# Sliding-window attention with queries on the partitions, a softmax maximum and turned probabilities

**Trace summary.** How to read it: one execution, slowest core, us unless ns; L and a number is a source line. 1 busy time by engine, 2 the same in 40 slices (tenths; PEclk the granted TensorE clock), 3 DMA queues, 4 the chain that set the end, 5 groups by cost and what they waited for, 6 DMA issues and landing times.

```text
span 2653.9 us, 44821 instructions; the slowest of 8 cores (2636.4 to 2653.9 us)
## 1 busy us (share of the span) xinstructions
PE 2458.6 (93%) x12944; PEld 1152.9 (43%) x12944; DVE 1593.9 (60%) x2284; ACT 1384.3 (52%) x2706; POOL 984.6 (37%) x1106
## 2 busy tenths in 40 slices
PE   2788999999999999999999999999999999999997
PEld 0333444444444444454454444544544544544543
DVE  6554858575767666547548448347456465465473
ACT  2444545554555454545547537546556466465462
POOL 2442727262636352322215316215324333243151
PEclk7898999999999999999999999999999999999999
DMA  9999958685867766326335335236245245253352
GB/s 225 155 217 241 203 176 206 177 210 169 204 188 197 198 168 217 124 76 240 111 115 178 117 131 205 79 138 213 76 150 193 86 143 187 76 193 117 112 181 97
DMA packets 63019, 430.58 MB, mean 162 GB/s; under 512 B 6976, under 2 KB 6976, under 8 KB 24768
## 3 DMA queue, kind: packets, MB, share of 16 engines
q1 hardware_dynamic: 50544, 325.47, 37.4%
q0 software_dynamic: 6192, 41.42, 11.7%
q10 hardware_dynamic: 6048, 60.82, 6.3%
HBM read 418.25 MB, written 73.40 MB: 185 GB/s over the span
## 4 chain that ended last, share of the span: by engine, by line
PE 78%; DMA 9%; ACT 8%; issue 4%; DVE 2%; ACTq 0%; POOL 0%; SPq 0%; DVEq 0%; POOLq 0%
PE ps L298 39%; PE ps L336 18%; PE ps L419 5%; DMA wslot<-wbf 5%; PE ps L444 4%; PE ps L492 4%; DMA wslot<-wall 3%; PE ps L281 2%; ACT win L648 2%; ACT win L657 1%; PE ps L391 1%; PE ps L460 1%; PE ps L452 1%; ACT sq L557 1%; ACT ta L605 1%
## 5 line engine op out<-in xcount | busy, mean ns | idle before, releaser
L298 PE MATMUL ps<-hn,wslot 128*128 128x512 bf16 x5632 | 1241.3, 382 | 62.0 <-DMA wslot<-wall 23.4
L805 DVE SCALAR_TENSOR_TENSOR ta<-ps,par_s,ta 128x511 f32<-128x511 f32 (+1 forms) x1408 | 961.8, 742 | 292.1 <-ACT ulast L610 251.9
L298 PEld LDWEIGHTS ps<-hn,wslot 128*128 128x128 bf16 x5632 | 553.1, 98 | 744.0 <-issue 95.3
L605 ACT ACTIVATE ta<-ps,par_s 128x512 f32<-128x512 f32 x704 | 543.3, 777 | 498.1 <-PE ps L298 497.4
L336 PE MATMUL ps<-actb,wslot 128*128 128x512 bf16 x2816 | 674.8, 387 | 3.2 <-DMA wslot<-wall 2.7
L980 POOL TENSOR_TENSOR actb<-ta 128x512 bf16<-128x512 f32 x352 | 452.2, 1285 | 423.1 <-ACT ta L589 417.9
L336 PEld LDWEIGHTS ps<-actb,wslot 128*128 128x128 bf16 x2816 | 269.5, 99 | 339.5 <-issue 54.7
L970 POOL TENSOR_TENSOR ta<-ta,corr 128x4 f32<-128x4 f32 x308 | 101.4, 329 | 743.5 <-DVE ta L805 742.6
L557 ACT ACTIVATE sq<-h 128x512 bf16<-128x512 f32 x320 | 189.0, 623 | 258.9 <-PE ps L281 118.4
L1066 POOL TENSOR_TENSOR win<-win,etab_s 128x512 bf16<-128x512 f32 x120 | 139.0, 1158 | 338.9 <-ACT win L648 338.9
L589 ACT ACTIVATE ta<-ta 128x512 f32<-128x512 f32 x352 | 223.7, 635 | 56.4 <-POOL ta L970 49.3
(11 more groups left out here) (77 smaller groups left out, 1393.1 us busy)
## 6 DMA issues: line engine op xcount, KB each, us to landing
wslot<-wbf SPq DMA_DIRECT2D x205, 1024.0 KB, 6.0
wslot<-wbf SPq DMA_DIRECT2D x120, 704.0 KB, 4.3
wbf<-wall POOLq DMA_DIRECT2D x21, 1024.0 KB, 17.9
hmid<-h ACTq DMA_DIRECT2D x8, 2048.0 KB, 9.5
h<-hmid ACTq DMA_DIRECT2D x16, 1024.0 KB, 8.7
out<-h ACTq DMA_DIRECT2D x8, 2048.0 KB, 9.5
wslot<-wall POOLq DMA_DIRECT2D x11, 1024.0 KB, 29.0
wbf<-wslot SPq DMA_DIRECT2D x11, 1024.0 KB, 16.6
```

Of the source, the lines that this page charges most:

```text
L298: mm = pe.matmul(ps[ch % 6][:, :], wslot[s][:, kc * 512 + sub * 128: kc * 512 + sub * 128 + 128], hn[:, kc, :], start=(kc == 0), stop=(kc ...
L605: act.activation(out=TA[k % 4][:, ag, :], in_=ps[ch % 6][:, :], func=AF.Identity, bias=pc(cb_col(l, jj, ag)), scale=pc(cw_col(l, 2, jj, ag ...
L805: dve.scalar_tensor_tensor(out=TA[k % 4][:, ag, sh:512], in0=ps[ch % 6][:, 0:512 - sh], scalar=pc(cw_col(l, tap, jj, ag)), in1=TA[k % 4][: ...
```

**Old kernel.**

| what | value |
|---|---|
| time, median of 3 runs | 2650.93 us (2650.65 to 2651.7) |
| the profiled execution's own time, and its span | 2654.97 us, 2653.9 us |
| PE busy | 2458.6 us (93%) |
| DVE, ACT, POOL busy | 1593.9, 1384.3, 984.6 us |
| chain that ended last | PE 78%, DMA 9%, ACT 8%, issue 4%, DVE 2% |
| L605 and L805, per instruction (convolution taps) | ACT 777 ns, DVE 742 ns |
| L557 ACT square, 512 columns | 623 ns |
| L1066 POOL mask, 512 columns | 1158 ns |
| L336 PE, output projection, 2816 products | 674.8 us |

**Computes.**

```python
    qkv = h @ w_qkv + b_qkv
...
    kb, vb = band(k), band(v)          # the block of 128 before, and the block itself
    scores = jnp.einsum('bnqkgd,bnskd->bnkgqs', q, kb).astype(jnp.float32) * (HEAD_DIM ** -0.5)
...
    scores = jnp.where(mask[None, :, None, None], scores + bias, -jnp.inf)
    m = jnp.maximum(jnp.max(scores, axis=-1, keepdims=True), sink)
    p = jnp.exp(scores - m)
    denom = jnp.sum(p, axis=-1, keepdims=True) + jnp.exp(sink - m)
    probs = (p / denom).astype(v.dtype)
    o = jnp.einsum('bnkgqs,bnskd->bnqkgd', probs, vb).reshape(B, S, N_HEADS * HEAD_DIM)
    return o @ w_o
```

**Change tried.** A unit of work is now a block of 128 queries for 4 heads, 16 units a window. The scores have the queries on the partitions and 256 keys along the row. VectorE adds the biased distance table (float32, with 1e30 where masked) to the negated scores and takes the minimum of the row, in which the sink's negated value stands as column 257. ScalarE applies the exp with that minimum as its bias, one instruction per head, and writes the row sum with it. VectorE takes the reciprocal, GpSimd multiplies by it and writes bfloat16, TensorE turns the 8 blocks of 128 x 128 into one PSUM bank, ScalarE copies that bank, and TensorE multiplies with the values stationary (64 columns, no padding). The result lies in `hn` and not in `mx`. The window runs in 19 stages; keys come before queries, the query, value and norm products are spread over the first stages, and the output projection starts in stage 7. The tables' loads and the removed functions are left out below.

```diff
+UNIT_HEADS = [HEADS[4 * cp + 2 * ci + hh] for cp in range(4) for hh in range(2) for ci in range(2)]
...
+        SC = [WIN[0][k].reshape([128, 1056])[:, 0:1028].rearrange("p (n k) -> p n k", n=4) for k in range(3)]
+        PN = [WIN[1][0].reshape([128, 1056])[:, 512 * k:512 * k + 512].bitcast(BF16).rearrange("p (n k) -> p n k", n=4)
+              for k in range(2)]
+        PT = [WIN[1][1].reshape([128, 1056])[:, 512 * k:512 * k + 512].bitcast(BF16) for k in range(2)]
+        nmax, den, rden = sb("nmax", [128, 3, 4], F32), sb("den", [128, 3, 4], F32), sb("rden", [128, 3, 4], F32)
...
+        psT = ps[4].bitcast(BF16)
...
-                order += [("q", f + 1, 0), ("q", f + 1, 1), ("kv", f + 1, 0)]
+                order += [("kv", f + 1, 0), ("q", f + 1, 0), ("q", f + 1, 1)]
                 order += [("out", f, d) for d in range(7)]
...
+        Q_BANK = (2, 3, 6, 7, 6, 6, 6, 6)
+        def keys(t, u):
+            return 128 if t == 0 and u % 4 == 0 else 0
...
+            def q_mms(m, j):
+                t = m - NT
+                s, loaded, got = piece("q", m, j // 4)
+                pe.wait_ge(loaded, got)
+                if j >= 2:
+                    if j == 2:
+                        pe.wait_ge(a_k, 4 * t + 2)
+                    elif j == 3:
+                        pe.wait_ge(a_k, 4 * t + 4)
+                    elif j == 4:
+                        pe.wait_ge(v_v, 4 * t + 4)
+                    else:
+                        pe.wait_ge(a_q, 8 * t + j)
+                elif j == 0:
+                    pe.wait_ge(v_t0, 44 * (m - 1) + 40)
+                for kc in range(KC):
+                    mm = pe.matmul(ps[Q_BANK[j]][:, :], wslot[s][:, kc * 512 + (j % 4) * 128: kc * 512 + (j % 4) * 128 + 128],
+                                   mx[:, kc, :], start=(kc == 0), stop=(kc == KC - 1))
+                mm.then_inc(pe_q, 1)
+            def v_mms(m, pair):
+                t = m - NT
+                s, loaded, got = piece("kv", m, 0)
+                if pair == 0:
+                    pe.wait_ge(a_q, 8 * t + 3)
                 else:
+                    pe.wait_ge(v_v, 4 * t + 2)
+                for tb in (2 * pair, 2 * pair + 1):
+                    off = (tb % 2) * 256
+                    for kc in range(KC):
+                        mm = pe.matmul(ps[6][:, off:off + 256], mx[:, kc, tb * 128:(tb + 1) * 128],
+                                       wslot[s][:, 2048 + kc * 256:2048 + (kc + 1) * 256], start=(kc == 0), stop=(kc == KC - 1))
+                    mm.then_inc(pe_v, 1)
+            def scores(t, u):
+                n = 16 * t + u
+                cp, qb = divmod(u, 4)
+                lo = keys(t, u)
+                if qb == 0:
+                    pe.wait_ge(a_q, 8 * t + 2 * cp + 2)
+                if u == 0:
+                    pe.wait_ge(a_k, 4 * t + 4)
+                    pe.wait_ge(v_t0, 44 * (t + NT))
+                if n >= 2:
+                    pe.wait_ge(v_sc, 2 * n - 2)
+                for ci in range(2):
+                    for hh in range(2):
+                        mm = pe.matmul(ps[2 * (n % 2) + hh][:, 256 * ci + lo:256 * ci + 256],
+                                       qT[64 * hh:64 * hh + 64, 2 * cp + ci, 128 * qb:128 * qb + 128],
+                                       kT[t % 2][64 * hh:64 * hh + 64, cp // 2, 128 * qb + lo:128 * qb + 256],
+                                       start=True, stop=True)
+                        if ci == 1:
+                            mm.then_inc(pe_s, 1)
+            def turned(n):
+                pe.wait_ge(a_pt, n + 1)
+            def turns(t, u):
+                n = 16 * t + u
+                pe.wait_ge(g_pn, n + 1)
+                if n >= 1:
+                    turned(n - 1)
+                if n == 0:
+                    pe.wait_ge(l_id, 16)
+                    pe.wait_ge(v_t0, 44 * NT)
+                for kb in range(keys(t, u) // 128, 2):
+                    for h in range(4):
+                        mm = pe.transpose(psT[:, 512 * kb + 128 * h:512 * kb + 128 * h + 128],
+                                          PN[n % 2][:, h, 128 * kb:128 * kb + 128], ident[:, :])
+                mm.then_inc(pe_t, 1)
+            def pv(t, u):
+                n = 16 * t + u
+                cp, qb = divmod(u, 4)
+                turned(n)
+                if qb % 2 == 0 and n >= 2:
+                    pe.wait_ge(v_o, n // 2)
+                k0 = keys(t, u) // 128
+                for kb in range(k0, 2):
+                    for hh in range(2):
+                        mm = pe.matmul(ps[5][64 * hh:64 * hh + 64, 256 * (qb % 2):256 * (qb % 2) + 256],
+                                       vv[:, (4 * t + qb - 1 + kb) % 5, 2 * (cp // 2) + hh, :],
+                                       PT[n % 2][:, 512 * kb + 256 * hh:512 * kb + 256 * hh + 256],
+                                       start=(kb == k0), stop=(kb == 1))
+                        if kb == 1:
+                            mm.then_inc(pe_pv, 1)
             def attention_window(f):
                 m = f + 1
                 t = m - NT
                 s, loaded, got = piece("kv", m, 0)
                 pe.wait_ge(loaded, got)
+                if f > 0:
+                    pe.wait_ge(v_y, 8 * f)
+                    pe.wait_ge(a_ln, norm_no["N", f + 1] - (2 if f + 2 < NF else 1) + 1)
                 for g in range(2):
                     for kc in range(KC):
+                        if g == 0:
+                            pe.wait_ge(v_mx, 8 * t + kc + 1)
+                        mm = pe.matmul(ps[6 + g][:, :], wslot[s][:, kc * 256 + g * 128: kc * 256 + g * 128 + 128],
                                        mx[:, kc, :], start=(kc == 0), stop=(kc == KC - 1))
                     mm.then_inc(pe_k, 1)
+                q_mms(m, 0)
+                q_mms(m, 1)
+                for st in range(19):
+                    if st < 16:
+                        scores(t, st)
+                    if st == 0:
+                        q_mms(m, 2)
+                        q_mms(m, 3)
+                    if st >= 3:
+                        pv(t, st - 3)
+                    if st in (1, 2):
+                        v_mms(m, st - 1)
+                    elif 3 <= st < 7:
+                        q_mms(m, st + 1)
+                    elif st >= 7:
+                        out_projection(f, 11 * (st - 7), 11 * (st - 7) + 6)
+                    if 2 <= st < 18:
+                        turns(t, st - 2)
+                    if st >= 7:
+                        out_projection(f, 11 * (st - 7) + 6, 11 * (st - 7) + 11)
+                    if 1 <= st < 9 and f + 2 < NF:
+                        norm_mm("P", f + 2, st - 1)
+                out_projection(f, 132, 150)
                 for d in range(8):
                     s, loaded, got = piece("o", m, d // 4)
                     if d % 4 == 0:
                         pe.wait_ge(loaded, got)
                     if d == 0:
+                        pe.wait_ge(v_sc, 32 * t + 32)
+                        turned(16 * t + 15)
                     if d >= 5:
                         pe.wait_ge(v_ho, 8 * t + d - 4)
                     for kc in range(KC):
                         if d == 0:
+                            pe.wait_ge(v_o, 8 * t + 2 * (kc // 2) + 2)
                         mm = pe.matmul(ps[d % 5][:, :], wslot[s][:, kc * 512 + (d % 4) * 128: kc * 512 + (d % 4) * 128 + 128],
...
+                out_projection(f, 150, 156)
                 norm_mm("N", m, 6)
                 norm_mm("N", m, 7)
+                out_projection(f, 156, 176)
...
+            def exps(t, u):
+                n = 16 * t + u
+                lo = keys(t, u)
+                if n >= 3:
+                    act.wait_ge(v_rd, n - 2)
+                act.wait_ge(v_mn, n + 1)
+                for h in range(4):
+                    act.activation(out=SC[n % 3][:, h, lo:257], in_=SC[n % 3][:, h, lo:257], func=AF.Exp, scale=-1.0,
+                                   bias=nmax[:, n % 3, h:h + 1], accum_out=den[:, n % 3, h:h + 1]).then_inc(a_ex, 1)
+            def q_out(t, c):
+                act.wait_ge(pe_q, 8 * t + c + 1)
+                act.activation(out=qT[:, c, :], in_=ps[Q_BANK[c]][:, :], func=AF.Identity, bias=pc(P_BQ + c)).then_inc(a_q, 1)
+            def turned_out(t, u):
+                n = 16 * t + u
+                act.wait_ge(pe_t, n + 1)
+                if n >= 2:
+                    act.wait_ge(pe_pv, 2 * n - 2)
+                lo = 4 * keys(t, u)
+                act.copy(PT[n % 2][:, lo:1024], psT[:, lo:1024]).then_inc(a_pt, 1)
             def attention_window(f):
                 m = f + 1
                 t = m - NT
                 for g in range(2):
                     act.wait_ge(pe_k, 2 * t + g + 1)
+                    act.activation(out=kT[t % 2][:, g, 128:640], in_=ps[6 + g][:, :], func=AF.Identity,
                                    bias=pc(P_BK + g)).then_inc(a_k, 1)
```

(171 more changed lines are left out.)

133 lines of the change are left out of this document (21 added, 112 removed).

**After the run.** Run time went up by 11.5%.

The changed kernel takes 2957.53 us against 2650.86 us, a ratio of 1.1145 [1.1128, 1.1162]: 307 us slower (the ratio makes it 304). Some executions were disturbed; ratios, and times where several are named, leave them out. The page of the changed kernel: its span, the busy time of each engine, and the granted clock of TensorE in 40 slices.

What follows compares the result with a forecast made beforehand. TensorE was taken to set the time: 8.5 us a window won with the waits, some 11.5 us lost, net 3 us times eight windows, 24 us slower: 2,674 us, range 2,622 to 2,735.

Steps and rivals of the forecast that it cites:

- The step that failed: In four early stages of a window, ScalarE's 3.0 and 1.3 us against TensorE's about 3.4 us: about 1 us lost in each.
- a little: Later stages of a window: a small loss without its own figure, put with 2 to 3 us at the normalisation's logarithm.
- The ring that was looked at: In the attention window, minimum, exps and reciprocal follow one another round a loop of about 3.5 us.
- The prices of ScalarE and VectorE: Per unit: exps an estimated 0.5 us each, copy about 1.0 us, minimum 1.2 us, biased sums 742 ns each.
- The rival: Set up for the experiments, without a chance: the loss is work, above all ScalarE's four exps with their row sums.
- 4.7 us a window: TensorE's scores, turns and value products: 22.8 us a window after the change, against 19.8 and 7.7 us before.
- The term that was too small: TensorE's 128 turns a window, priced at the 66 ns of the row-sum products, 8.4 us.

**Why the prediction was wrong.**

The forecast was slower by 24 us, at 2,674 us; the kernel became 307 us slower (2957.53 against 2650.86 us, ratio 1.1145). The side was right and the size was not; the 307 us lie far outside the range, which ended at 2,735 us.

**The main cause is order, not work.** In the changed kernel TensorE's and ScalarE's program order closes the softmax of a unit into a ring, a chain in which each step waits for the one before and the first for the last. A stage of the window ends with a product of the next tile's norm, whose square ScalarE computes behind the exps of that same stage, and the next scores stand behind that product. So scores, biased sums, minimum, exps, the eviction of a query block, copy, square and norm product ran one after another, 8.2 us a stage, in which TensorE had about 3.4 us of work (3.2 us in a stage of the fastest reordered kernel in which it did not wait). In the later stages the value products waited for a copy that stood behind the exps of the stage before, and two stages took 9.9 us, where a stage without a wait took 3.6. A middle window grew from 84.4 to 126.8 us. With the norm products moved behind the next scores alone the kernel took 2854.5 to 2879.0 us; with the value products one stage later alone, 2884.9 us; with both, 2787.6 us; with the norm products set at the end of the following stage and one eviction moved as well, 2720.2 us (the best order tried), with the same busy time of ScalarE (58.35 us) and of GpSimd (33.00 us) in a loop of 90 us instead of 113. So 71% of the loss, by the ratios, went with order alone.

**The step that failed** is the one that priced the early stages at about 1 us of loss each, in four stages. It set the sum of ScalarE's operations in a stage (4.3 us) against the sum of TensorE's (3.4 us) and took the larger, as if both ran side by side. That holds only if no engine's next piece depends on the other's present one. Here such a stage took 8.2 us, so 4.8 us were lost in it, and not only four stages were slow: stages 1 to 8 took 63.1 us, 7.9 us each. The later stages, for which "a little" was put down, lost about 2.7 us in two. The last window shows the same by itself: it has no norm products of a next tile, and lasts 106.0 us where a middle one lasts 126.8. Its scores in stages 3 to 7, by the timeline of TensorE, follow in 5.4 us on average, (2728.66 - 2707.18) / 4:

```profile
2707.18 0.39 PE L438 MATMUL ps<-kT,qT 64*128 64x256 bf16 x4
...
2728.66 0.39 PE L438 MATMUL ps<-kT,qT 64*128 64x256 bf16 x4
```

**The ring that was looked at was too short.** The prediction followed minimum, exps and reciprocal round VectorE and ScalarE, 3.5 us, and added no loss for it. It left out that TensorE's program order is a link too: a wait at the head of a stage keeps back everything behind it, the scores that would start the next round included. A shorter operation on an engine that is 60% busy therefore counted for much: with the minimum taken over one column, so that the row maximum is left out, 128 operations took 0.16 us each instead of 1.21, 134 us less in all, and the kernel took 2843.3 us, 114 us less.

**The prices of ScalarE and VectorE were right.** Exps at 0.50 us (estimated 0.5), the copy at 1.0 (1.0), the minimum at 1.22 (1.2), biased sums at 0.69 us (0.74). ScalarE's row sums, which show as instructions of their own of 0.19 us, overlap the next exp: the exps follow at 0.49 us. The rival, that ScalarE's work is the limit, falls with the reordered kernels: the same 58.35 us of its work fit into a loop of 90 us instead of 113.

**TensorE's products came out dearer, through the turns and through its clock, and the prediction left the clock out.** Scores, turns (the transpositions of the probabilities) and value products were to save 4.7 us a window. Before, the groups of the attention's own products took 89.5 + 66.6 + 43.1 + 17.9 = 217.1 us in all eight windows; in the changed kernel 86.3 + 59.7 + 54.1 + 1.1 = 201.2, 2.0 us a window less; with the best order 187.6 us, 3.7 us a window less. The term that was too small is the turns, 86.3 / 8 = 10.8 us a window where 8.4 was forecast; scores and value products took 14.4 us, as forecast. The clock shows mostly in the products around them. In the loop of a middle window the granted clock was 0.85, a mixture of the levels 2.4 and 1.2 GHz, against 1.00 in a window of the kernel before; it was 0.92 with the best order. Eight query products in a row took 1.90 us at the upper level and up to 3.60 us after a wait of 4.35 us. The same 512 query products took 155.9 us instead of 111.8, the same 256 of the value projection 42.1 instead of 29.3, and the same 2,816 of the output projection 703.7 instead of 674.8: 85.8 us more, at most 10.7 of the 42.4 us that a middle window grew. Part of this is the end of each short burst (1.90 us for eight, against 8 x 0.218 in long rows); the rest goes with the clock, which was low where TensorE waited. It comes on top of the waits and went with them: of the 231.1 us of span that the best order gained (2949.6 to 2718.5 us), 164.0 were idle time of TensorE and 67.1 its busy time (2522.2 to 2455.1). The Trainium skill (TensorE: Matmul & The Clock Gate, section "HAM oscillation — how this bites in real kernels") describes a loop whose waits drop the clock again on every pass; the trace agrees in the main, with a granted clock of 0.79 from stage 1 to stage 8, where in six of the eight stages the product group behind the wait ran long, and 1.00 as soon as the output projections run in one piece.

**How such a loss is found.** The profile shows TensorE busy for 86% of the span, VectorE for 60% and ScalarE for 52%, so no busy share names the cause; the waits of TensorE do, and the timeline of one stage shows the ring. The Trainium skill (Perfetto Trace Analysis, section "Optimization Strategy") says that the same gap coming back can mean too few buffers in SBUF or PSUM. Here it came back at every stage, and most of it was not that: with the same buffers and another order of the products most of the gaps went. What is left is in part that: of 15.2 us of waits in a middle window of the best order, 7.1 us are query products and products of the value projection that wait for the PSUM bank they share to be emptied.

**Open.** The best order still leaves 3.3% (ratio 1.0329 [1.0275, 1.0383]). Its trace shows TensorE waiting some 15 us in a middle window, against 4.3 us before. Whether one more PSUM bank or yet another order takes these waits away was not tried, and the two moves that came last were not measured apart.

**What to carry to other kernels.**

Before adding up busy times by engine, write down for one turn of the loop which instruction of each engine stands ahead of which, and follow the longest ring through both data and program order; its length divided by the turns it spans is the floor of a turn, however idle the engines are. When a longer chain of engines replaces a shorter one, work that only borrows a slot in the loop, such as a norm of the next tile, should consume what was finished a turn earlier and stand behind the instruction that starts the next turn.

**What was not expected of the hardware.**

In this loop a wait cost TensorE twice: a group of eight query products, 1.90 us at the upper level, took 2.56 to 3.60 us after waits of 2.4 to 4.4 us, while the granted clock fell to 0.67 in the stretch from 2026 to 2036 us. ScalarE's read of the row sum is a record of its own of 187 ns after every exp, and hides: an exp of 0.50 us and a read of 0.19 us together come every 0.49 us.
